# A top-256 selection by bitwise search on ScalarE in place of VectorE's rounds, and a reordered head of the first paired chunk

## The chip, the cores and the metric

One core of a Trainium2 chip. The metric is the device time of one execution in microseconds (us). The engines of a core run their own instruction lists and wait for each other by semaphores: TensorE (PE, matmuls into PSUM), VectorE (DVE), ScalarE (ACT), GpSimd (POOL) and SyncE (SP, which issues most DMAs here).

## The reference

Two layers of a decoder trunk on 1024 tokens of width 1024, all in float32. Layer 0 is a sparse attention beside a gated MLP over positions, layer 1 a convolution module; each is followed by an MLP with a squared ReLU and hidden width 4096. The part that the change touches is the selection of keys: for each query the 256 highest of its causal scores are kept, and ties go to the lower index.

```python
logits = jnp.einsum('bqhe,bse->bqhs', qib, ki32)
score = jnp.einsum('bqh,bqhs->bqs', wib, jax.nn.relu(logits))
score = jnp.where(causal[None], score, -jnp.inf)
_, idx = lax.top_k(score, topk)          # topk = 256, queries in blocks of 128
att = jnp.einsum('bqhd,bqkd->bqhk', qb, k_sel) * (HEAD_DIM ** -0.5)
...
def channel_mixer(x, g_norm, w1, w2):
    h = rms_norm(x, g_norm)
    return x + jnp.square(jax.nn.relu(h @ w1)) @ w2
```

## The kernel before, in words

Every product is made in float32 accuracy from three matmuls of parts: each operand is split into a high part, rounded to the engine's fp32r form, and a low part, the rest. A *unit* is a 128-row block of weights against 512 tokens: 8 k slices of 3 matmuls. For a unit, SP loads the block into one of two `raw` slots, ACT makes the high part (`split_main`, L1808), POOL the low part (L1433), and PE multiplies; the splits run three units ahead of PE.

The order of work is written out by hand for each engine. It goes: projection and first attention (to 290 us), output projection of the first 512 tokens (to 334), the first MLP on these tokens (`ff0` half 0, three chunks of 16 units, 334 to 598), attention of the other tokens (to 711), their output projection (to 752), then products in a Strassen-like form for the MLP of both halves ("paired" chunks), the convolution module and the second MLP.

*The MLP stage of 334 to 598 us.* A chunk is 8 up units and 8 down units; u counts the units from 0 to 47. For an up unit DVE applies ReLU and the norm (`relu_scaled`, L2854), ACT squares it (`hidden_hi`: L2087 and L2089), and POOL makes the low part of the result (`hidden_lo`, L1603), which the first down unit reads, k by k. ACT's order in an up unit is the split for unit u+3, then `hidden_hi` of u; POOL's is the same. For a down unit DVE adds the residual (L2664).

*The selection.* The scores of query tile t are 128 x 128(t+1). DVE takes out the eight highest of each row by MAX8 (`late_topk`, L2474) and replaces them by a mark (MATCH_REPLACE8, L2472); 32 such rounds make 256. In this stage DVE does tiles 4 and 5 together (32 rounds), then 6 and 7 (19 rounds), then 6 alone (13). Tile 7's last 13 rounds lie in the slots of the second attention (`LATE_SLOTS`). DVE turns the marks of tile 4 into an additive mask (`mask`, L2540), POOL those of tiles 5, 6 and 7 (L1556), and the attention's DVE step (L2552) adds the mask to the logits, ACT takes exponentials (L1865), PE transposes them (L1069).

*The head of the first paired chunk, from 752 us.* Products are numbered g, each is half a unit; four with one v share activations, two share a weight pair. Each needs the high and low parts of a weight pair (`split_weights`, `low_weights`) and of an activation pair (`split_activations`, `low_activations`), of which some are sums of blocks (`sum_weights`, L2743 and L2745, and `sum_activations`, L2776). The norm of the second 512 tokens comes from PE's `mean_of`, ACT's `root_of` and DVE's `norm_of`, and `normalise_second` applies it. POOL makes the low parts of the first weight pairs and of the first activations. SP saves 2 MB of the second input to memory (`keep_second_input`, L930) after the fourth load of a weight pair (L964).

Of the kernel before, what the change touches and what calls it, by code (L numbers as in the profile page):

```python
# [22 lines left out]
ALU = mybir.AluOpType  # L23
# [93 lines left out]
assert sum(LATE_SLOTS.values()) == 2 * (ROUNDS - ROUNDS_67)  # L117


def late_groups_at(u, end):  # L120

    cost = [sum(t + 1.5 for t in tiles) for tiles in LATE_GROUPS]
    at = [sum(cost[:n + 1]) * end / sum(cost) for n in range(len(cost))]
# [4 lines left out]
LATE_STEPS += [(7, take) for _ in range(ROUNDS - ROUNDS_67) for take in range(2)]  # L128
# [133 lines left out]
EARLY_PAIRS = 4 - SOLO0  # L262
TERMS = 7
# [184 lines left out]
def build(nc, x_t, positions, inv_freq, weights, gains, g_head, g_vb, w_s, b_s, w_dw, out_t):  # L448
    with ExitStack() as ctx:
# [114 lines left out]
        rms_second, _ = put("rms_second", at, [P, HALF])  # L564
        b_first, _ = put("b_first", 16 * KB, [P, 2, 4, HALF], F32R)
# [87 lines left out]
        q_split = sem("q_split")  # L653
        late_mask = sem("late_mask")
# [208 lines left out]
        def _(sp):  # L863
# [74 lines left out]
            def pair_loads(session):  # L938

                for n in range(SESSION_LOADS[session], SESSION_LOADS[session + 1]):  # L940
# [24 lines left out]
                    if session == 0 and nth == W_SLOTS - 1:  # L965
                        keep_second_input()
# [74 lines left out]
        def _(pe):  # L1041
# [372 lines left out]
        def _(pool):  # L1414
# [128 lines left out]

            def split_queries(t):
# [17 lines left out]

            def first_low_activations(v, z):
                pool.wait_ge(b_hi, 2 * v + z + 1)
                pool.wait_ge(b_lo, 2 * v + z)
                T(b_halves(v, z, 1), b_source(v, z), b_halves(v, z, 0).bitcast(F32), ALU.subtract).then_inc(b_lo, 1)
# [56 lines left out]
            for name, half, _, count in STAGES:  # L1623
# [62 lines left out]
        def _(act):  # L1686
# [391 lines left out]

            def mlp(stage, half, hidden, following):
                first, ups = FIRST[stage, half], UPS[stage, half]  # L2080
                for q in chunks_of(stage):
                    def hidden_hi(i, r):
# [16 lines left out]
                    units(first + 16 * q, 8, both(hidden_hi, squares), unrolled=squares is not None,  # L2099
# [16 lines left out]
                    units(first + 16 * q + 8, 8, job, mean=mean)  # L2116
# [65 lines left out]
            def pair_splits(session):  # L2182

                first, end = SESSION[session], SESSION[session + 1]
                for m in range(first // 2, first // 2 + W_AHEAD // 2):
                    if session or m:
                        split_weights(m)
                    if session == 0 and m:
                        split_activations(1, m - 1)
                for g in range(first, end):  # L2190
                    v, p = g // 4 + 1, g % 4
                    if g == 2:
                        root_of("ff0_1")
# [4 lines left out]
                    if p in (1, 2) and v >= first // 4 + 2 and 4 * v < end:  # L2198
# [74 lines left out]
        def _(dve):  # L2273
# [203 lines left out]

            def topk_maxima(z, tiles, done):
# [63 lines left out]
            def attention_slot(a, half=0):  # L2542
# [6 lines left out]
                if t > 4 and h == 0:  # L2549
                    dve.wait_ge(late_mask, t - 4)  # L2550
# [19 lines left out]
                if a in LATE_SLOTS:  # L2570
                    late_topk(LATE_SLOTS[a])
# [145 lines left out]
            def low_activations(v, z):  # L2717
                dve.wait_ge(b_hi, 2 * v + z + 1)
                if v == 2:
                    dve.wait_ge(b_lo, 4)  # L2720
# [3 lines left out]
            def low_weights(m):  # L2724
                dve.wait_ge(w_hi, m + 1)
                if m == 4:
                    dve.wait_ge(w_lo, 4)
# [101 lines left out]
            def mlp(stage, half, following):  # L2829
# [15 lines left out]
                for q in chunks_of(stage):  # L2845
# [21 lines left out]
                    if (stage, half) == ("ff0", 0):  # L2867
                        residual = add_residual(down, half)
                        for r in range(16):
# [7 lines left out]
                            for tiles in late_groups_at(u, 16 * SOLO0 - 2):  # L2877
                                late_topk(2 * len(tiles))
                            if u == 16 * SOLO0 - 2:
# [261 lines left out]
```

## Time and profile before

| | us |
|---|---|
| median of 3 runs | 2074.3 (2073.2 to 2074.98) |
| the profiled execution | 2077.41 |
| its span | 2075.7 |
| PE busy | 2035.8 (98%) |
| DVE busy | 1609.7 (78%) |
| ACT busy | 972.6 (47%) |
| POOL busy | 878.5 (42%) |

The times of rows come from the profiled execution and count from the start of its span. A busy share is a mean over stages that have different limits, so the stage at hand has to be looked at: the view of windows gives the busy time of each engine in a stretch, the view of waits how long an engine stood and what released it, the timeline single instructions, and the view by line and form the mean duration of one kind. A timeline row has start, duration, engine, line, operation, output and inputs, count, and in brackets the idle time before it with its releaser. TensorE's granted clock is given as a share of full speed (1.00 is 2.4 GHz, 0.50 is 1.2 GHz).

### The profile page before, as it was taken

The page shows a single profiled execution, that of the slowest core. Times are in us where ns is not written, and L with a number is a line of the kernel's source. Part 1 is how long each engine was busy: PE and PEld are TensorE (multiplying, and loading weights), DVE is VectorE, ACT ScalarE, POOL GpSimd, SP SyncE. Part 2 cuts the span into 40 slices and gives each one's busy share as a digit, 9 for nine tenths or more (in the row PEclk, how much of TensorE's full clock was granted, in tenths as well). Part 3 has the DMA queues.
Part 4 walks back from the last instruction along what each step waited for, and adds up shares of the span by engine and source line. Part 5 has one row for each costly group of instructions (what it writes and reads, how often), then busy time and mean ns, then how long its engine had stood idle before and what let it go on. Part 6 is the DMA issues. An engine that isn't in the chain of part 4 may idle for free.

```text
span 2075.7 us, 28415 instructions
## 1 busy us (share of the span) xinstructions
PE 2035.8 (98%) x9594; PEld 1701.9 (82%) x9594; DVE 1609.7 (78%) x2314; ACT 972.6 (47%) x1420; POOL 878.5 (42%) x565
## 2 busy tenths in 40 slices
PE   8999899999989999999999999999999999999999
PEld 7788788888879877888888888888888888888887
DVE  6698758999988367976888744889963587979877
ACT  6644665332336546443323255444365346463562
POOL 5865674654551140026556456857664700000000
PEclk9999999999999999999999999999999999999999
DMA  5221022323221154323232322323353453434433
GB/s 214 93 70 62 30 83 104 120 92 102 73 71 44 63 180 152 132 72 102 94 101 94 98 92 93 102 100 133 123 187 96 162 208 117 163 132 140 151 126 122
DMA packets 83044, 233.12 MB, mean 112 GB/s; under 512 B 7648, under 2 KB 8032, under 8 KB 81376
## 3 DMA queue, kind: packets, MB, share of 16 engines
q1 hardware_dynamic: 79312, 225.09, 32.2%
q10 hardware_dynamic: 3600, 6.32, 0.8%
q8 instruction: 77, 1.26, 0.2%
q14 instruction: 55, 0.45, 0.1%
HBM read 214.60 MB, written 16.78 MB: 111 GB/s over the span
## 4 chain that ended last, share of the span: by engine, by line
PE 84%; DVE 6%; issue 4%; POOL 4%; ACT 1%; DMA 1%; DVEq 0%; ACTq 0%; POOLq 0%; SPq 0%
PE psum L1044 17%; PE psum L1046 17%; PE psum L1045 17%; PE psum L1376 8%; PE psum L1378 8%; PE psum L1377 8%; PE psum L1219 2%; PE psum L1069 2%; DVE small L2474 1%; DVE score L2472 1%; POOL w_buf L1433 1%; DVE psum L2688 1%; PE psum L1195 1%; PE psum L1126 1%; PE psum L1343 0%
## 5 line engine op out<-in xcount | busy, mean ns | idle before, releaser
L1433 POOL TENSOR_TENSOR w_buf<-raw,w_buf 128x1024 fp32r<-128x1024 f32 x218 | 530.5, 2435 | 480.1 <-ACT w_buf L1808 458.5
L1808 ACT ACTIVATE w_buf<-raw 128x1024 fp32r<-128x1024 f32 x204 | 214.6, 1053 | 247.3 <-PE psum L1046 179.9
L1376 PE MATMUL psum<-hid_buf,w_buf 128*128 128x512 f32 x784 | 306.6, 391 | 6.3 <-DVE hid_buf L2721 6.3
L1377 PE MATMUL psum<-hid_buf,w_buf 128*128 128x512 f32 x784 | 306.2, 391 | 0.0
L1378 PE MATMUL psum<-hid_buf,w_buf 128*128 128x512 f32 x784 | 306.2, 391 | 0.0
L1044 PE MATMUL psum<-hid_buf,w_buf 128*128 128x512 f32 x768 | 299.9, 390 | 0.0
L1046 PE MATMUL psum<-hid_buf,w_buf 128*128 128x512 f32 x768 | 299.1, 389 | 0.0
L1045 PE MATMUL psum<-hid_buf,w_buf 128*128 128x512 f32 x768 | 299.0, 389 | 0.0
L1044 PE MATMUL psum<-h_buf,w_buf 128*128 128x512 f32 x768 | 298.8, 389 | 0.0
L1045 PE MATMUL psum<-h_buf,w_buf 128*128 128x512 f32 x768 | 298.8, 389 | 0.0
L1046 PE MATMUL psum<-h_buf,w_buf 128*128 128x512 f32 x768 | 298.8, 389 | 0.0
L2688 DVE SCALAR_TENSOR_TENSOR psum<-y_buf,wdw,psum 128x512 f32<-128x512 f32 x435 | 294.9, 751 | 0.0
L1376 PEld LDWEIGHTS psum<-hid_buf,w_buf 128*128 128x128 f32 x784 | 147.9, 189 | 38.2 <-issue 4.5
L1377 PEld LDWEIGHTS psum<-hid_buf,w_buf 128*128 128x128 f32 x784 | 148.0, 189 | 30.8
L1378 PEld LDWEIGHTS psum<-hid_buf,w_buf 128*128 128x128 f32 x784 | 147.9, 189 | 30.8
L1046 PEld LDWEIGHTS psum<-hid_buf,w_buf 128*128 128x128 f32 x768 | 144.2, 188 | 30.2
L1044 PEld LDWEIGHTS psum<-h_buf,w_buf 128*128 128x128 f32 x768 | 144.1, 188 | 30.1
L1045 PEld LDWEIGHTS psum<-hid_buf,w_buf 128*128 128x128 f32 x768 | 144.3, 188 | 29.8
L1045 PEld LDWEIGHTS psum<-h_buf,w_buf 128*128 128x128 f32 x768 | 144.1, 188 | 29.9
L1044 PEld LDWEIGHTS psum<-hid_buf,w_buf 128*128 128x128 f32 x768 | 144.2, 188 | 29.8
L1046 PEld LDWEIGHTS psum<-h_buf,w_buf 128*128 128x128 f32 x768 | 144.1, 188 | 29.9
L2472 DVE MATCH_REPLACE8 score<-small,score 128x640 f32<-128x640 f32 (+3 forms) x128 | 129.5, 1027 | 0.0
(341 smaller groups left out, 3590.5 us busy)
## 6 DMA issues: line engine op xcount, KB each, us to landing
raw<-weights SPq DMA_DIRECT2D x298, 512.0 KB, 3.5
w_more<-weights SPq DMA_DIRECT2D x66, 512.0 KB, 4.4
xt<-x_t SPq DMA_DIRECT2D x2, 2048.0 KB, 8.1
x_early<-xt SPq DMA_DIRECT2D x2, 2048.0 KB, 8.2
h_first<-x_early SPq DMA_DIRECT2D x2, 2048.0 KB, 8.7
out_t<-xt SPq DMA_DIRECT2D x16, 256.0 KB, 2.0
x_in<-x_t SPq DMA_DIRECT2D x12, 256.0 KB, 6.5
m_kept<-m_ring ACTq DMA_DIRECT2D x12, 256.0 KB, 2.0
```

What stands on the lines that cost most here:

```text
L1044: nc.tensor.matmul(acc, lhs_hi, rhs_hi, start=first, stop=False)
L1045: nc.tensor.matmul(acc, lhs_hi, rhs_lo, start=False, stop=False)
L1046: return nc.tensor.matmul(acc, lhs_lo, rhs_hi, start=False, stop=last)
L1069: tr = nc.tensor.transpose(dst, src, ident[:])
L1219: mm = nc.tensor.matmul(psum[:, 7, h * HD:(h + 1) * HD], slot(pt_buf, a, P * (t + 1))[:, b * P:(b + 1) * P], v_tok[:, b, :], start=(b == 0 ...
L1376: nc.tensor.matmul(acc, hi, b_split(v, 0, j), start=start, stop=False, skip_group_check=True)
L1377: nc.tensor.matmul(acc, hi, b_split(v, 1, j), start=False, stop=False, skip_group_check=True)
L1378: mm = nc.tensor.matmul(acc, lo, b_split(v, 0, j), start=False, stop=j == 3, skip_group_check=True)
L1433: nc.gpsimd.tensor_tensor(dst_lo, src, dst_hi.bitcast(F32), ALU.subtract).then_inc(done, 1)
L1808: nc.scalar.activation(w_buf[:, 0, :, slot * P:(slot + 1) * P], raw[:, slot % 2], ACT.Copy).then_inc(hi_up, 1)
L2472: ins = V.match_replace(out=s, in_to_replace=top8[t % 2], in_values=s, imm_value=TAKEN)
L2688: ins = V.scalar_tensor_tensor(out=c_buf[:, ct, :] if k == CONV - 1 else acc, in0=yflat(ct, k), scalar=wdw[:, ct, k:k + 1], in1=acc, op0=A ...
```

## The change

The top 256 of tiles 6 and 7 are no longer found by rounds. For each row the kernel searches the bits of the 256th highest value: first its sign, then whether it is zero or large, then seven exponent bits and 23 mantissa bits. A step counts on ACT how many scores lie above a candidate (a Sign over the whole row with a summing output), for both tiles, and updates the candidate by operations on one column, each round of which waits for the one before. There are 33 steps, one in each unit u of the stage with u mod 16 other than 6 and 7, behind `hidden_hi` of that unit. `select_found` on DVE then finds the exact value, counts the ties to be kept by a scan, and writes the additive mask; it runs in u = 39 for tile 6 and u = 43 for tile 7. DVE's rounds on tiles 4 and 5 are spread over u up to 45, and POOL masks tile 5 alone. The constants are written by POOL's memsets early, and a DVE scan of 23 elements makes the powers of two ahead of the stage.

In the head of the first paired chunk the save of the second input goes behind the twelfth pair load, the mean on PE behind product 0, POOL keeps the low parts of weight pairs 0 and 3 alone, and DVE and ACT run in another order.

```diff
-ROUNDS_67 = 19
-LATE_GROUPS = [(4, 5)] * ROUNDS + [(6, 7)] * ROUNDS_67 + [(6,)] * (ROUNDS - ROUNDS_67)
-LATE_SLOTS = {**{a: 1 for a in range(34, 55) if a not in (42, 50)}, **{a: 2 for a in (36, 37, 43, 45, 51, 53, 54)}}
+LATE_GROUPS = [(4, 5)] * ROUNDS
+SOUGHT = (6, 7)
+EXPONENTS = (64, 32, 16, 8, 4, 2, 1)
+SEARCH_AT = {u: sum(1 for at in range(16 * SOLO0) if at % 16 not in (6, 7) and at < u) for u in range(16 * SOLO0)
+             if u % 16 not in (6, 7)}
+SELECT_AT = (16 * SOLO0 - 9, 16 * SOLO0 - 5)
...
-                    if session == 0 and nth == W_SLOTS - 1:
+                    if session == 0 and nth == 3 * W_SLOTS - 1:
                         keep_second_input()
...
-                    if g == 2:
+                    if g == 1:
                         mean_of("ff0_1", sum_lo)
...
                         split_queries(t)
-                        mask(t)
+                        if t not in SOUGHT:
+                            mask(t)
                     units(first, 8, last=True)
-                    for m in range(3):
-                        first_low_weights(m)
-                    for z in range(2):
-                        first_low_activations(1, z)
+                    first_low_weights(0)
+                    pool.wait_ge(w_lo, 3)
                     first_low_weights(3)
...
+            def search_step(n):
+                def count(scale, bias):
+                    def op(z):
+                        x = score[SOUGHT[z]]
+                        return nc.scalar.activation((sign_out, strict)[z][:, 0:x.shape[1]], x[:], ACT.Sign, scale=scale(z), bias=bias(z),
+                                                    accum_out=of(z, SUM_))
+                    both_tiles(op)
+                    tiles_done()
+
+                def test(bias, dst=TEST):
+                    both_tiles(lambda z: small(z, of(z, dst), of(z, SUM_), ACT.Sign, bias=bias(z)))
+                    tiles_done()
...
+                elif n < 3 + len(EXPONENTS):
+                    at = n - 3
+                    count(lambda z: of(z, SIDES + at), lambda z: of(z, CAND))
+                    test(lambda z: of(z, CUT))
+                    both_tiles(lambda z: small(z, of(z, FACTOR), of(z, TEST), ACT.Relu))
+                    tiles_done()
+                    both_tiles(lambda z: small(z, of(z, FACTOR), of(z, FACTOR), ACT.Identity, 2.0 ** EXPONENTS[at] - 1.0,
+                                               const(CONST_ONE)))
+                    tiles_done()
+                    both_tiles(lambda z: small(z, of(z, CAND), of(z, CAND), ACT.Copy, of(z, FACTOR)))
...
+                    j = n - 3 - len(EXPONENTS)
+                    count(lambda z: of(z, SIDE), lambda z: of(z, CAND))
+                    test(lambda z: of(z, CUT))
+                    if j < MANTISSA - 1:
+                        both_tiles(lambda z: small(z, of(z, CAND), of(z, STEPS + j + 1), ACT.Identity, of(z, TEST),
+                                                   of(z, CAND)))
...
+                link(V.scalar_tensor_tensor(out=above, in0=x, scalar=col(SIDE), in1=more.broadcast_to([P, n]), op0=ALU.mult,
+                                            op1=ALU.is_lt, accum_out=col(SUM_)))
...
+                link(V.tensor_scalar(above, x, low, None, ALU.is_gt, ALU.add, accum_out=col(SUM_)))
+                link(V.tensor_scalar(need, col(SUM_), -1.0, float(TOPK), ALU.mult, ALU.add))
+                link(V.tensor_scalar(ties, x, low, None, ALU.is_equal))
+                link(V.tensor_tensor_scan(order, find_consts[:, CONST_ONE:CONST_ONE + 1].broadcast_to([P, n]), ties, 0.0, ALU.mult, ALU.add))
+                link(V.scalar_tensor_tensor(out=order, in0=order, scalar=need, in1=ties, op0=ALU.is_le, op1=ALU.mult))
+                link(V.scalar_tensor_tensor(out=x, in0=order, scalar=-1.0, in1=above, op0=ALU.add, op1=ALU.add))
+                link(V.tensor_scalar(x, x, NEG, None, ALU.mult))
...
                 if session == 0:
                     split_sums("ff0_1")
-                    sum_weights((2 + W_AHEAD) // 2)
+                    low_weights(1)
                     norm_of("ff0_1", rms_second)
+                    low_activations(1, 0)
+                    low_weights(2)
+                    low_activations(1, 1)
                     for k in range(4):
                         normalise_second(k, rms_second)
+                    sum_weights(4)
+                    for z in range(2):
+                        sum_activations(2, z)
```

ACT's order in the up units of the first MLP stage, before, from the first hidden block on:

```order
L2087 ACTIVATE s_ring<-t_ring 128x512
L2089 ACTIVATE hid_buf<-s_ring 128x512
L1808 ACTIVATE w_buf<-raw 128x8x128
L2087 ACTIVATE s_ring<-t_ring 128x512
L2089 ACTIVATE hid_buf<-s_ring 128x512
L1808 ACTIVATE w_buf<-raw 128x8x128
```

And after, one up unit with an exponent step (L1823 is the split, L2200 and L2202 the hidden block, L2120 the counts, L2112 and L2113 the operations on one column):

```order
L1823 ACTIVATE w_buf<-raw 128x8x128
L2200 ACTIVATE s_ring<-t_ring 128x512
L2202 ACTIVATE hid_buf<-s_ring 128x512
L2120 ACTIVATE sign_out,find<-score_87,find 128x896
L2120 ACTIVATE strict,find<-score_89,find 128x1024
L2113 ACTIVATE find<-find 128x1 x2
L2112 ACTIVATE find<-find 128x1 x2
L2113 ACTIVATE find<-find,find_consts 128x1 x2
L2112 ACTIVATE find<-find 128x1 x2
L1823 ACTIVATE w_buf<-raw 128x8x128
```

Between the hidden block of one unit and the split for a later one there now stand two counts and four pairs of operations on one column.

DVE's order in the head of the first paired chunk, before, from the split of the sums for the mean on:

```order
L2290 CAST sum_hi<-psum 128x512
L2291 TENSOR_TENSOR sum_lo<-psum,sum_hi 128x512
L2743 TENSOR_TENSOR w_kept_134<-raw 128x1024
L2298 TENSOR_TENSOR psum<-psum,root 128x512
L2299 SCALAR_TENSOR_TENSOR psum<-psum,root 128x512
L2300 SCALAR_TENSOR_TENSOR rms_second<-psum,root 128x512
L2780 TENSOR_TENSOR h_second<-h_second,rms_second 128x512 x4
L2728 TENSOR_TENSOR w_buf<-w_kept_134,w_buf 128x2x4x128
L2743 TENSOR_TENSOR w_kept_134<-w_more 128x1024
L2776 TENSOR_TENSOR b_kept<-h_second,h_first 128x1024 x2
L2935 TENSOR_TENSOR pair_hid<-psum,pair_hid 128x512
```

And after, from the same place (L2873 is `low_weights`, L2866 `low_activations`, L2888 `sum_weights`, L2925 `normalise_second`, L2921 `sum_activations`):

```order
L2409 CAST sum_hi<-psum 128x512
L2410 TENSOR_TENSOR sum_lo<-psum,sum_hi 128x512
L2873 TENSOR_TENSOR w_buf<-raw,w_buf 128x2x4x128
L2417 TENSOR_TENSOR psum<-psum,root 128x512
L2418 SCALAR_TENSOR_TENSOR psum<-psum,root 128x512
L2419 SCALAR_TENSOR_TENSOR rms_second<-psum,root 128x512
L2866 TENSOR_TENSOR hid_buf<-h_first,hid_buf 128x1024
L2873 TENSOR_TENSOR w_buf<-w_more,w_buf 128x2x4x128
L2866 TENSOR_TENSOR hid_buf<-h_first,hid_buf 128x1024
L2925 TENSOR_TENSOR h_second<-h_second,rms_second 128x512 x4
L2888 TENSOR_TENSOR w_kept_134<-raw 128x1024
L2921 TENSOR_TENSOR b_kept<-h_second,h_first 128x1024 x2
```

The first sum of weights, which stood ahead of the norm, stands behind it and behind the normalisation, and the low parts of two weight pairs and of two activations, before on POOL, stand between.

## Rows read from the trace of the kernel before

**Rows 1.** The waits of PE over the whole span: total, times, longest in us

```profile
PE psum L1376 <- DVE hid_buf L2721: 6.3, 2, 4.1
```

**Rows 2.** Windows, first up units: length, busy PE, PEld, DVE, ACT, POOL, clock, DMA, GB/s

```profile
347.00:385.00 38.00, 38.00 (x170) 31.42 (x169) 38.00 (x69) 17.42 (x24) 28.41 (x16) 1.00 0.43 152
```

**Rows 3.** Timeline of ACT at the first hidden block of the MLP stage

```profile
346.70 0.63 ACT L2087 ACTIVATE s_ring<-t_ring 128x512 f32<-128x512 f32 x1 [2.95 <-DVE t_ring L2854]
347.44 0.63 ACT L2089 ACTIVATE hid_buf<-s_ring 128x512 fp32r<-128x512 f32 x1
347.98 1.05 ACT L1808 ACTIVATE w_buf<-raw 128x1024 fp32r<-128x1024 f32 x1
```

**Rows 4.** ACT by line and form: busy us, mean ns, idle before and releasers

```profile
L1865 ACT ACTIVATE p_buf<-s_buf,small 128x896 f32<-128x896 f32 x8 | 8.3, 1043 | 9.0 <-DVE small L2552 9.0
L1865 ACT ACTIVATE p_buf<-s_buf,small 128x1024 f32<-128x1024 f32 x8 | 9.2, 1149 | 10.6 <-DVE small L2552 10.4 <-PE psum L1069 0.3
L1865 ACT ACTIVATION_READ_ACCUMULATOR p_buf<-s_buf,small 128x1 f32 x48 | 9.1, 189 | 0.0
L1924 ACT ACTIVATE u_ring<-y_buf,wdw 128x512 f32<-128x512 f32 x22 | 15.8, 717 | 9.7 <-POOL c_buf L1576 9.7
L1719 ACT ACTIVATE junk<-gain 128x8 f32<-128x8 f32 x1 | 0.2, 208 | 2.0 <-DMA gain<-gains 2.0
```

**Rows 5.** Timeline of ACT: two operations, the second reading the first's output

```profile
91.03 0.69 ACT L1765 ACTIVATE qz<-psum,small 128x512 f32<-128x512 f32 x1
91.75 0.60 ACT L1767 ACTIVATE psum<-qz 128x512 f32<-128x512 f32 x1
```

**Rows 6.** Timeline of POOL at the end of the first up block

```profile
379.60 2.42 POOL L1433 TENSOR_TENSOR w_buf<-raw,w_buf 128x1024 fp32r<-128x1024 f32 x1
382.24 1.30 POOL L1603 TENSOR_TENSOR hid_buf<-s_ring,hid_buf 128x512 f32 x1 [0.23 <-ACT hid_buf L2089]
```

**Rows 7.** Timeline of PE: first down unit, k 6 and 7; start of the second attention

```profile
383.11 0.39 PE L1044 MATMUL psum<-hid_buf,w_buf 128*128 128x512 f32 x1
383.79 0.40 PE L1044 MATMUL psum<-hid_buf,w_buf 128*128 128x512 f32 x1
...
602.63 0.77 PE L1069 MATMUL psum<-ident,p_buf 128*128 128x128 f32 x5 [4.14 <-ACT p_buf L1865]
```

**Rows 8.** Windows at the start of the second attention

```profile
602.00:608.00 6.00, 5.37 (x27) 5.01 (x28) 3.02 (x6) 3.17 (x8) 0.38 (x1) 0.72 0.00 0
```

**Rows 9.** DVE by line and form

```profile
L2474 DVE MAX8 small<-score 128x8 f32<-128x896 f32 x32 | 35.0, 1093 | 1.0
L2526 DVE RECIPROCAL small<-small 128x8 f32<-128x8 f32 x8 | 1.6, 199 | 1.4 <-ACT p_buf L1865 1.4
```

**Rows 10.** Timeline of DVE at the end of the MLP stage

```profile
558.34 0.42 DVE L2510 TENSOR_SCALAR q_stack<-q_tok 128x512 fp32r<-128x512 f32 x1
...
599.60 1.15 DVE L2540 TENSOR_SCALAR score<-score 128x640 f32<-128x640 f32 x1
600.79 0.82 DVE L2552 CUSTOM_DVE_ANT_0 s_buf<-psum,score 128x640 f32<-128x640 f32 x1
```

**Rows 11.** The waits in the second attention, 600 to 712 us

```profile
DVE s_buf L2552 <- POOL score L1556: 2.9, 1, 2.9
```

**Rows 12.** Timeline of DVE in the head of the first paired chunk

```profile
754.88 0.69 DVE L2291 TENSOR_TENSOR sum_lo<-psum,sum_hi 128x512 fp32r<-128x512 f32 x1
763.49 2.29 DVE L2743 TENSOR_TENSOR w_kept<-raw 128x1024 f32<-128x1024 f32 x1 [7.93 <-DMA raw<-weights]
767.88 2.53 DVE L2780 TENSOR_TENSOR h_second<-h_second,rms_second 128x512 f32<-128x512 f32 x4
773.23 2.35 DVE L2776 TENSOR_TENSOR b_kept<-h_second,h_first 128x1024 f32<-128x1024 f32 x2
```

**Rows 13.** Timeline of PE: first matmul of product 4 and of product 16

```profile
763.53 0.39 PE L1376 MATMUL psum<-hid_buf,w_buf 128*128 128x512 f32 x1
806.30 0.39 PE L1376 MATMUL psum<-hid_buf,w_buf 128*128 128x512 f32 x1
```

More of the change, by code:

```diff
@@ L110 @@
 STEPS_01 = 2 * (LEFT_OUT + ROUNDS)
-ROUNDS_67 = 19
-LATE_GROUPS = [(4, 5)] * ROUNDS + [(6, 7)] * ROUNDS_67 + [(6,)] * (ROUNDS - ROUNDS_67)
-LATE_SLOTS = {**{a: 1 for a in range(34, 55) if a not in (42, 50)}, **{a: 2 for a in (36, 37, 43, 45, 51, 53, 54)}}
-assert sum(LATE_SLOTS.values()) == 2 * (ROUNDS - ROUNDS_67)
+LATE_GROUPS = [(4, 5)] * ROUNDS
+SOUGHT = (6, 7)
+EXPONENTS = (64, 32, 16, 8, 4, 2, 1)
+MANTISSA = 23
+TINY = 2.0 ** -126
+SEARCH_STEPS = 3 + len(EXPONENTS) + MANTISSA
+SEARCH_AT = {u: sum(1 for at in range(16 * SOLO0) if at % 16 not in (6, 7) and at < u) for u in range(16 * SOLO0)
+             if u % 16 not in (6, 7)}
+SELECT_AT = (16 * SOLO0 - 9, 16 * SOLO0 - 5)
+assert SEARCH_STEPS <= sum(u < SELECT_AT[0] - 2 for u in SEARCH_AT)
 def late_groups_at(u, end):
-    cost = [sum(t + 1.5 for t in tiles) for tiles in LATE_GROUPS]
-    at = [sum(cost[:n + 1]) * end / sum(cost) for n in range(len(cost))]
+    at = [(n + 1) * end / ROUNDS for n in range(ROUNDS)]
     return [tiles for tiles, when in zip(LATE_GROUPS, at) if u < when <= u + 1]
 LATE_STEPS = [(t, take) for tiles in LATE_GROUPS for take in range(2) for t in tiles]
-LATE_STEPS += [(7, take) for _ in range(ROUNDS - ROUNDS_67) for take in range(2)]
 def late_step_before(n):
@@ L262 @@
 EARLY_PAIRS = 4 - SOLO0
+SEARCH_CONSTS = ([0.0, -0.5, 1.0, -TINY, -4.0] + [P * (t + 1) - 511.5 for t in SOUGHT] + [2.0 ** -s for s in EXPONENTS])
+CONST_ZERO, CONST_HALF, CONST_ONE, CONST_TINY, CONST_FOUR, CONST_POS = range(6)
+CONST_EXP = CONST_POS + len(SOUGHT)
+CONST_MAN = CONST_EXP + len(EXPONENTS)
+SUM_, TEST, SIDE, CUT, CAND, FACTOR, KEPT, SIDES, STEPS = 0, 1, 2, 3, 4, 5, 6, 8, 16
 TERMS = 7
@@ L2077, in pre, with of, const, both_tiles @@
                                 swish_of(k // 4, k % 4)
+            def of(z, at, width=1):
+                return find[:, z, at:at + width]
+            def const(at, width=1):
+                return find_consts[:, at:at + width]
+            def both_tiles(op):
+                for z in range(2):
+                    op(z).then_inc(act_chain, 1)
+                chain[0] += 2
+            def tiles_done():
+                act.wait_ge(act_chain, chain[0])
+            def small(z, dst, src, func, scale=1.0, bias=None):
+                if bias is None:
+                    return nc.scalar.activation(dst, src, func, scale=scale)
+                return nc.scalar.activation(dst, src, func, scale=scale, bias=bias)
@@ L2081, in mlp, with search, job @@
                 for q in chunks_of(stage):
+                    def search(at):
+                        def job(i, r):
+                            u = 16 * q + at + 4 * i + r
+                            if u in SEARCH_AT and SEARCH_AT[u] < SEARCH_STEPS:
+                                search_step(SEARCH_AT[u])
+                        return job if (stage, half) == ("ff0", 0) else None
                     def hidden_hi(i, r):
@@ L2098, in mlp @@
                         squares = conv_squares(0)
-                    units(first + 16 * q, 8, both(hidden_hi, squares), unrolled=squares is not None,
+                    units(first + 16 * q, 8, both(hidden_hi, squares, search(0)),
+                          unrolled=squares is not None or (stage, half) == ("ff0", 0),
                           mean=None if q or (stage, half) == ("ff0", 1) else name_of(stage, half))
@@ L2115, in mlp @@
                     mean = "conv0" if q == chunks_of(stage)[-1] and (stage, half) == ("ff0", 1) else None
-                    units(first + 16 * q + 8, 8, job, mean=mean)
+                    units(first + 16 * q + 8, 8, both(job, search(8)), mean=mean, unrolled=(stage, half) == ("ff0", 0))
             def keep_second(g):
@@ L2184, in pair_splits @@
                 first, end = SESSION[session], SESSION[session + 1]
-                for m in range(first // 2, first // 2 + W_AHEAD // 2):
-                    if session or m:
+                if session:
+                    for m in range(first // 2, first // 2 + W_AHEAD // 2):
                         split_weights(m)
-                    if session == 0 and m:
-                        split_activations(1, m - 1)
+                else:
+                    split_weights(1)
+                    root_of("ff0_1")
+                    split_activations(1, 0)
+                    split_weights(2)
+                    split_activations(1, 1)
                 for g in range(first, end):
                     v, p = g // 4 + 1, g % 4
-                    if g == 2:
-                        root_of("ff0_1")
                     if g > first and copied(g - 1):
@@ L2197, in pair_splits @@
                         seed(stage_of(g), p)
-                    if p in (1, 2) and v >= first // 4 + 2 and 4 * v < end:
+                    if session == 0 and g == 4:
+                        split_activations(2, 0)
+                        split_activations(2, 1)
+                    if p in (1, 2) and v >= first // 4 + 2 + (session == 0) and 4 * v < end:
                         split_activations(v, p - 1)
@@ L2965, in pair_sums @@
                         normalise_second(2 * g - 5, rms_second)
-                    if v >= first // 4 + 2 and 4 * v < end:
+                    if v >= first // 4 + 2 + (session == 0) and 4 * v < end:
                         if p == 0 and PRODUCTS[v][1] in B_SUMS:
```

95 lines of the change are left out of this document (83 added, 12 removed).

## The prediction

> **What bounds the kernel now.** I read the page's busy shares first: TensorE (PE) is busy for 98% of the span, so little can be won where it never stops, and much can be lost. The waits of PE come next: few are long, and two touch the change, 6.3 us for VectorE's low halves in the first paired chunk [rows 1], and a stop at the start of the second attention, to which term 2 comes. The windows over the first MLP stage then show PE without a gap and VectorE (DVE) busy all the time, while ScalarE (ACT) is busy for 17.42 of 38 us [rows 2]. The change moves work from the one to the other, in a stage where PE does not wait. So inside this stage nothing can be gained, and I looked for two things: whether ACT and GpSimd (POOL) still deliver in time there, and what the head and the attention behind it get back.
>
> **What ACT has to do, a unit at a time.** A unit is 24 matmuls, 5.44 us (the first matmuls of two k stand 0.69 apart [rows 7], eight k make a unit). In an up unit ACT splits a weight block and makes one hidden block. Start to start this takes 346.70 to 347.98, 1.28 us, for the hidden block, and 1.05 less an overlap of 0.09 for the split (a 0.63 is followed after 0.54), 0.96 [rows 3]: 2.24 of 5.44.
>
> A search step adds two wide counts and rounds of tiny dependent ones. The counts by the nearest rows: 1.04 and 1.15 for 896 and 1024 elements with a bias operand and a sum, 0.19 for the second sum's read (the first lies beside the next count), and 0.09 for a scale operand more (717 against 632 ns for the same shape without operands [rows 3, 4]): 2.47. A tiny operation: the nearest row is 208 ns for 128x8 [rows 4]; two in a row overlap by about 0.10, and a dependent one starts 0.03 after the end of the one before [rows 5], so a round of two is 0.21 + 0.21 - 0.10 + 0.03 = 0.35, with one operand 0.51, with two 0.67. An exponent step (four rounds) is then 4.35, a mantissa step (two) 3.66, the first two 3.69 and 3.33. Bounds: a tiny operation could cost half of that row (step 3.3) or a third more (5.0).
>
> **Term 1, the first block of eight up units: +8.3 us.** It holds six steps: 3.69 + 3.33 + 4 x 4.35 = 24.4 us. From 347.98 ACT also has seven splits (6.7) and seven hidden blocks (9.0), together 40.1: the hidden block of unit 7 is ready at 388.1. POOL is behind by more, since it must do split, hidden, split, hidden (2.42 + 1.30 twice, 7.4) from the moment the second last split is there, 3.5 earlier: 392.1. Before, that last low half was ready at 383.54, and PE's first down unit took it at 383.79 [rows 6, 7]. PE waits 392.1 - 383.8 = 8.3, in pieces over the starts and the late k of that unit. Bounds: nothing up to 14; at 3.4 us a step ACT falls behind by only 0.2 us a unit and recovers in units 6 and 7, which carry no step.
>
> **Term 2, the clock after it: +1.7.** After the stop of 4.14 us at the second attention the granted clock fell to a mean of 0.72 over 6 us, a loss of 0.28 x 6 = 1.7 us [rows 7, 8]. I charge it once; 0 to 3.4 (two falls).
>
> **Term 3, the later blocks: +1.5.** In the second chunk six steps of 3.66 make an up unit 5.90 against 5.44, 2.8 us behind after six; ACT recovers in the two free units, POOL's 3.7 us of a unit not wholly: +1.2 (0 to 3.5). The third has five steps and three free units: 0. Ahead of the stage DVE waits for the constants and scans 23 elements before the norm, some 0.3.
>
> **Term 4, the two selections: +0.5.** Each is seven wide and nine tiny linked operations. Wide: three with two inputs, the scan and the counting compare at the rate of MAX8, 1.09 for 896; the two plain ones at 0.42 for 512, so 0.74 [rows 9, 10]. Tile 6: 5 x 1.09 + 2 x 0.74 + 9 x 0.20 + 16 gaps of 0.04 = 9.4; tile 7 by the same rates 10.4. The scan stands in no row; I bound it by the plain rate (0.74) and by a double MAX8 (2.2), and take MAX8 as the nearest. The first selection lies in unit 39, ahead of the split of the next queries, which PE takes two units (10.88) later: 0.75 + 9.4 + 1.15 + 0.1 - 10.88 = +0.5 (0 to 4). The second lies in unit 43. From that unit's end on PE (576.7, four units before the end of unit 47) DVE has three residual additions (0.60), three rounds on tiles 4 and 5 (2 x 1408 elements at MAX8's rate, 3.4), a residual, the mask 1.19 and the scores 0.82 [rows 10]: 14.6 + 10.4 ends at 601.7, where the row of before ends at 601.61. So I expect the stop of 4.14 to stay (the plain rate would take off 1.1; if the plain operations run as slowly as the mask at 599.60, 1.80 ns an element, 1.8 is added).
>
> The Trainium skill, page "DVE: opcode table, instruction layouts, handler registers and perf-mode slots", section "6. Datapath and trigger behaviour", says that the built-in scan feeds a result back to an earlier stage and runs at half throughput. No trace row here shows a wide scan; by that sentence the two selections would be 1.1 and 1.25 longer.
>
> **Term 5, the second attention: -1.7.** The 26 steps of tile 7's selection leave its slots, and two masks leave POOL. The mask wait of 2.9 us on DVE [rows 11] was partly covered for PE; I count 0.7 of it, and 1.0 for the pauses of PE that follow on those steps (0.7 to 2.5 together).
>
> **Term 6, the head of the first paired chunk: -5.3.** Before, the 2 MB save of the second input stood behind the fourth pair load on SP's queue, and DVE waited 7.93 us for the load behind it, with the norm queued behind that wait. Product 4 began at 763.53 and product 16 at 806.30 [rows 12, 13]: 42.8 us for twelve products of 2.72 (half a unit), 10.1 lost. After, the save is eight loads later and the norm does not stand behind a load. The mean, one product earlier, costs PE 0.8, since its split ends at 755.57 [rows 12] and product 1 could start at 754.9 (three products and the mean's two matmuls of 0.23 before 763.53). But DVE takes over five low halves from POOL. From 755.6 to the second low half of the activations of products 12 to 15 it has 21 operations of 1024 elements at 1.15, 15 of 512 at 0.64 [rows 12] and some 1.8 of waiting for the root: 35.5, so 791.1 to 791.4. PE, without a wait until there, would start product 12 at 786.1 and want that half at 787.5: it waits some 4.0, and product 16 starts at 801.0 instead of 806.3. Bounds: 0 to 8. The cover that the moved save needs is four further slots of the loads; if it is gone, a pair load of the following products comes late by up to the 7.9 that DVE waited.
>
> **Sum.** 8.3 + 1.7 + 1.5 + 0.5 - 1.7 - 5.3 = +5.0. The profiled execution took 2077.41 (span 2075.7), so 2082.4 for a profiled one; it lies 3.1 above the median 2074.3, and on that median the forecast is 2079.3 us.
>
> **Rivals.**
> - *The steps fit (faster).* If a step costs 3.4 us or less, terms 1 and 2 and the 1.2 of term 3 vanish: 0.8 - 7.0 = -6.2, 2068.1. For it: only the tiny operations decide, and no row shows a chain of them. Against it: the counts alone take 2.47 of the 3.2 that a unit leaves. If the stop at the attention shrinks too, 2063.
> - *The steps are dearer.* At 5.0 us on average term 1 grows by 6 x 0.9 = 5.6, there are two clock falls (+1.7), and the second chunk is later by a further 2.3: 2088.9. For it: each tiny round waits for the one before.
> - *The head's wait only moves.* If DVE reaches the low halves of product 12 more than 5 us later than I counted, term 6 is nothing: 2084.6. For it: DVE was busy from 763 on in the head, and gets POOL's splits on top. Against it: 7.93 us of pure waiting go.
> - *A scan at twice MAX8's time.* Selections of 10.5 and 11.6: 1.1 on the queries and 1.2 on the attention's start, +2.3, 2081.6. The page cited above would have it so; the rows neither.
>
> **How the numbers follow.** Chances: the forecast 0.40 (own range 2073 to 2085), the steps fit 0.31, dearer steps 0.12, the head's wait moves 0.10, the slow scan 0.07. A measurement of this kernel tells 0.2%, 4.1 us, from no change, so faster is below 2070.2 and slower above 2078.4. The forecast gives 0.14 to the same and 0.26 to slower; steps that fit 0.24 to faster and 0.07 to the same; the scan 0.02 and 0.05; dearer steps and the moved wait all to slower: 0.24, 0.23, 0.53. The range 2066 to 2089 reaches from steps that fit with a little of the stop gone to dearer steps.
>
> **What would show it.** Term 1: PE waits at the first down unit of the stage for POOL's low halves, 8 us in all, and ACT busy without a pause from 347 to 388; two counts from start to the first tiny operation 2.5, an exponent step 4.35. Term 2: a clock of 0.5 for some 3 us after it. Term 4: selections of 9.4 and 10.4, and a stop of about 4 us before the second attention's exponentials. Term 6: no wait of DVE for a load in the head, PE's longest wait before product 12, and product 16 some 37 us after product 4 (764.3 to 801.0). I am wrong if PE does not wait in the first down unit, if the attention starts without a stop, or if product 16 comes at the same distance as before.

## The result and the profile after

The changed kernel takes 2095.28 us (median of 4 runs, 2093.9 to 2095.55) against 2074.64 for the kernel before (4 runs): a ratio of 1.0098, with a 95% interval of 1.0085 to 1.0111. It is slower by 20.6 us. The forecast was slower by 5.0, with a range that ended at 2089, so the sign was right and the size was not. The profiled execution took 2095.29 (span 2093.6), 17.9 more than the profiled one of before, which lies 2.8 above the median of its kernel; the table below compares these two executions and so adds up to 17.9.

Both traces hold the same 9594 matmul records, almost all in the same order, so the start of one matmul can be compared with the start of the same one before. How far it lies behind, and what each stretch adds:

| stretch, by the time in the trace before | shift at its end | it adds | forecast |
|---|---|---|---|
| up to the first up units (347) | -1.45 | -1.45 | +0.3 |
| first block of up units and its down units (390) | +8.00 | +9.45 | +10.0 (terms 1, 2) |
| second chunk (474) | +9.27 | +1.27 | +1.2 (term 3) |
| queries of tile 4, first down units of the third chunk (566.6) | +14.72 | +5.45 | +0.5 (term 4) |
| from there to the first exponentials of the attention (602.63) | +23.74 | +9.0 | 0 (term 4) |
| second attention (700) | +20.80 | -2.94 | -1.7 (term 5) |
| head of the first paired chunk (740 to 806.3) | +17.52 | -3.28 | -5.3 (term 6) |
| the rest | +17.9 | +0.4 | 0 |

The first line is no effect of the change. It lies before the first search step, and in later kernels with the same code there it was anything from -1.8 to +0.4. It is the clock: over 217 to 223 us, behind a stop of 1.68 that both kernels have, the granted clock had a mean of 0.72 before (for a part of it 0.50, the lower level of 1.2 GHz), a loss of 0.28 x 6 = 1.7, and 1.00 after; in experiment 7, which has the code of after there, it was 0.72 again. The 0.3 of term 3 ahead of the stage does not show: from 290 to 347 the shift stays between -1.39 and -1.45.

The fifth line is a difference of two things: up to unit 47 the second selection adds 13.3, a stop of 11.4 and a low clock behind it (a mean of 0.60 over 618 to 623), and 4.3 come back where the stop of 4.14 [rows 7] falls away.

The waits of PE in the trace after (total, times, longest, in us) show the same places. They answer to [rows 1]:

```profile
PE psum L1213 <- issue: 11.4, 1, 11.4
PE psum L1062 <- POOL hid_buf L1619: 6.2, 3, 3.4
PE psum L1087 <- DVE q_stack L2660: 3.7, 1, 3.7
PE psum L1394 <- DVE hid_buf L2866: 3.2, 2, 1.7
```

The second line is the overloaded first block, as forecast (5.3 of it; the rest is the second chunk); the first and third are new stops in places where a selection stands just ahead on DVE; the wait for the exponentials (4.14 us before) is no longer among them.

*The search.* One exponent step on ACT in the trace after:

```profile
364.06 0.63 ACT L2202 ACTIVATE hid_buf<-s_ring 128x512 fp32r<-128x512 f32 x1
364.60 1.12 ACT L2120 ACTIVATE sign_out<-score,find 128x896 f32<-128x896 f32 x1
365.63 0.18 ACT L2120 ACTIVATION_READ_ACCUMULATOR sign_out<-score,find 128x1 f32 x1
365.72 1.23 ACT L2120 ACTIVATE strict<-score,find 128x1024 f32<-128x1024 f32 x1
366.85 0.18 ACT L2120 ACTIVATION_READ_ACCUMULATOR strict<-score,find 128x1 f32 x1
367.07 0.48 ACT L2113 ACTIVATE find<-find 128x1 f32<-128x1 f32 x2
367.58 0.30 ACT L2112 ACTIVATE find<-find 128x1 f32<-128x1 f32 x2
367.91 0.48 ACT L2113 ACTIVATE find<-find,find_consts 128x1 f32<-128x1 f32 x2
368.42 0.48 ACT L2112 ACTIVATE find<-find 128x1 f32<-128x1 f32 x2
368.93 1.06 ACT L1823 ACTIVATE w_buf<-raw 128x1024 fp32r<-128x1024 f32 x1
```

From 364.60 to 368.93 are 4.33 us (4.35 in the forecast); the counts take 2.47, as worked out. ACT goes without a pause from 347 to 386.6, and PE stops at the start and at the late k of the first down unit, where [rows 7] had it run at 383.11 and 383.79:

```profile
379.09 0.50 PE L1062 MATMUL psum<-hid_buf,w_buf 128*128 128x512 f32 x1 [0.82 <-POOL w_buf L1451]
386.84 0.79 PE L1062 MATMUL psum<-hid_buf,w_buf 128*128 128x512 f32 x1 [3.38 <-POOL hid_buf L1619]
390.37 0.79 PE L1062 MATMUL psum<-hid_buf,w_buf 128*128 128x512 f32 x1 [1.89 <-POOL hid_buf L1619]
```

*The second selection.* DVE beside POOL, in the trace after, both timelines cut to what matters:

```profile
594.72 0.15 DVE L2608 TENSOR_SCALAR find<-find 128x1 f32<-128x1 f32 x1
594.90 2.22 DVE L2609 SCALAR_TENSOR_TENSOR find<-find 128x1 f32<-128x1 f32 x1
...
598.86 2.04 DVE L2615 TENSOR_TENSOR find<-find 128x1 f32<-128x1 f32 x1
600.93 0.16 DVE L2616 TENSOR_TENSOR find<-find 128x1 f32<-128x1 f32 x1
...
603.09 2.69 DVE L2621 TENSOR_SCALAR equal<-score,find 128x1024 f32<-128x1024 f32 x1
605.81 2.29 DVE L2622 TENSOR_TENSOR_SCAN sign_out<-find_consts,equal 128x1024 f32<-128x1024 f32 x1
608.13 1.28 DVE L2623 SCALAR_TENSOR_TENSOR sign_out<-sign_out,find,equal 128x1024 f32<-128x1024 f32 x1
609.46 3.24 DVE L2624 SCALAR_TENSOR_TENSOR score<-sign_out,strict 128x1024 f32<-128x1024 f32 x1
612.73 0.98 DVE L2625 TENSOR_SCALAR score<-score 128x1024 f32<-128x1024 f32 x1
```

```profile
594.71 2.39 POOL L1451 TENSOR_TENSOR w_buf<-raw,w_buf 128x1024 fp32r<-128x1024 f32 x1 [2.12 <-ACT w_buf L1823]
597.42 3.46 POOL L1451 TENSOR_TENSOR w_buf<-raw,w_buf 128x1024 fp32r<-128x1024 f32 x1 [0.32 <-ACT w_buf L1823]
602.83 2.40 POOL L1451 TENSOR_TENSOR w_buf<-raw,w_buf 128x1024 fp32r<-128x1024 f32 x1 [1.95 <-ACT w_buf L1823]
608.25 3.36 POOL L1451 TENSOR_TENSOR w_buf<-raw,w_buf 128x1024 fp32r<-128x1024 f32 x1 [3.03 <-ACT w_buf L1823]
```

An operation on one column takes 2.04 us at 598.86 and its like, right after it, 0.16. The long ones end with a subtraction of POOL: 597.12 with 597.10, 600.90 with 600.88; the one at 609.46 ends 1.1 us after POOL's at 611.61, and takes 1.22 by itself (experiment 3). The whole selection takes 19.0 us (594.72 to 613.71), the first one 12.65 (563.24 to 575.89); the forecast had 10.4 and 9.4. In the first, two operations with two inputs met subtractions of POOL:

```profile
563.42 2.12 DVE L2609 SCALAR_TENSOR_TENSOR find<-find 128x1 f32<-128x1 f32 x1
565.76 1.96 DVE L2612 SCALAR_TENSOR_TENSOR strict<-score,find 128x896 f32<-128x896 f32 x1
```

```profile
563.11 2.41 POOL L1451 TENSOR_TENSOR w_buf<-raw,w_buf 128x1024 fp32r<-128x1024 f32 x1
565.46 1.31 POOL L1619 TENSOR_TENSOR hid_buf<-s_ring,hid_buf 128x512 f32 x1
```

Against 0.16 and 1.15 for their like without POOL they lose 2.8 us, so that 9.9 would be left.

What stands behind the selection on DVE, and PE's stop:

```profile
613.75 0.69 DVE L2811 TENSOR_TENSOR xt<-xt,psum 128x512 f32<-128x512 f32 x1
...
617.66 0.68 DVE L2811 TENSOR_TENSOR xt<-xt,psum 128x512 f32<-128x512 f32 x1
```

```profile
606.70 0.39 PE L1064 MATMUL psum<-hid_buf,w_buf 128*128 128x512 f32 x1
618.44 0.76 PE L1213 MATMUL psum<-k_t,q_t 128*128 128x512 f32 x1 [11.36 <-issue]
```

The view names no releaser ("issue"), but in the code the scores ahead of unit 47 wait for a PSUM bank that a residual addition has to read (`unit_read`), and that addition ends at 618.34. In experiment 3 the addition ends at 609.86 and these scores start at 609.96, 0.10 later as here. PE stopped here, before unit 47, and not, as I had reckoned, behind it. In the trace before, the same two rows stand 0.47 apart, the addition ending at 591.70:

```profile
591.02 0.68 DVE L2664 TENSOR_TENSOR xt<-xt,psum 128x512 f32<-128x512 f32 x1
592.17 0.39 PE L1195 MATMUL psum<-k_t,q_t 128*128 128x512 f32 x1
```

### The profile page after: what moved, and what is told of

It reads as the page before. It is cut to its first block, busy times and chain, and to the rows that moved or that the text cites. A ratio compares the mean times of both kernels' runs of the same rounds, so it can differ in the third digit from the quotient of the medians.

```text
span 2093.6 us, 28349 instructions
## 1 busy us (share of the span) xinstructions
PE 2036.9 (97%) x9594; PEld 1699.8 (81%) x9594; DVE 1505.7 (72%) x2163; ACT 1093.5 (52%) x1726; POOL 865.5 (41%) x573
## 4 chain that ended last, share of the span: by engine, by line
PE 82%; issue 4%; DVE 4%; POOL 2%; ACT 1%; POOLq 0%; DVEq 0%; ACTq 0%
PE psum L1062 16%; PE psum L1063 16%; PE psum L1064 16%; PE psum L1394 8%; PE psum L1396 8%; PE psum L1395 8%; PE psum L1237 3%; PE psum L1087 2%; PE psum L1361 1%; PE psum L1365 1%; PE psum L1363 1%; POOL hid_buf L1619 1%; PE psum L1213 1%; POOL w_buf L1451 1%; PE psum L1214 1%
## 5 line engine op out<-in xcount | busy, mean ns | idle before, releaser
L1823 ACT ACTIVATE w_buf<-raw 128x1024 fp32r<-128x1024 f32 x204 | 215.0, 1054 | 198.5 <-PE psum L1064 126.4
L2811 DVE TENSOR_TENSOR xt<-xt,psum 128x512 f32<-128x512 f32 (+1 forms) x96 | 65.7, 685 | 129.6 <-PE psum L1064 124.2
```

Of the source, the lines that this page charges most:

```text
L1823: nc.scalar.activation(w_buf[:, 0, :, slot * P:(slot + 1) * P], raw[:, slot % 2], ACT.Copy).then_inc(hi_up, 1)
L2811: V.tensor_tensor(x, x, psum[:, r, :], ALU.add).then_inc(unit_read, 1)
```

## The experiments

**1. The head alone, in the kernel before** (save behind the twelfth load, mean behind product 0, the new orders of POOL, ACT and DVE):

```diff
-                    if session == 0 and nth == W_SLOTS - 1:
+                    if session == 0 and nth == 3 * W_SLOTS - 1:
...
-                    if g == 2:
+                    if g == 1:
...
-                    sum_weights((2 + W_AHEAD) // 2)
+                    low_weights(1)
                     norm_of("ff0_1", rms_second)
+                    low_activations(1, 0)
+                    low_weights(2)
+                    low_activations(1, 1)
```

> The kernel before with the reordered head alone (save behind the twelfth pair load, mean behind product 0, the new orders of POOL, ACT and DVE). Theory: the head gives 4.1 us, as the distance between the two traces shrinks by that much between products 1 and 16, and it gives them by itself: 2074.6 - 4.1 = 2070.5. Rival: what shrinks there is the shift that the earlier stages left (a late start absorbed by some slack), and the head alone gives less than 1 us: 2074.

Measured 2072.63 against 2075.39, ratio 0.9987 (0.9977 to 0.9997): 2.8 us faster, 0.6 to 4.8 by the interval. In its trace the stretch from 740 to 806.3 gives 3.3 us, as it does in the changed kernel. The head gains by itself, and the rival, under 1 us, falls by the trace; the interval alone only just leaves it room. It is less than the 4.1 expected, since the mean, a product earlier, takes back 0.9 before product 4.

**2. The save alone:** only the first of these lines.

> The kernel before with the 2 MB save moved behind the twelfth pair load and nothing else. If the order of DVE, ACT and POOL is what pays, VectorE's wait of 7.9 us for the load goes, but what is gained of the head's 10.1 us is less than 2 us: 2072.6 or more. If the load was the whole matter, this alone gives what the whole head gives: 2070.5 or less.

Measured 2076.24 against 2075.39, ratio 1.0002 (0.9993 to 1.0012): no difference. In its trace DVE still waits 5.71 us for the load, and its next long operation then takes 4.71 beside POOL:

```profile
758.94 1.95 DVE L2743 TENSOR_TENSOR w_kept<-raw 128x1024 f32<-128x1024 f32 x1 [5.71 <-DMA raw<-weights]
762.99 4.71 DVE L2780 TENSOR_TENSOR h_second<-h_second,rms_second 128x512 f32<-128x512 f32 x4
```

The expectation that the wait would go was wrong. The load in question can be issued only when POOL has made the low part that is read from the same slot: that ends at 755.08 here and at 757.44 before, and the load is issued at 755.11 and 757.46. It lands 3.7 us later here and 5.9 before, so the save cost it 2.2 of the 7.9. The place of the save alone pays nothing; what pays is the new order of the engines' work, though no run has that order with the save in its old place.

**3. POOL kept quiet beside the second selection** (the low parts of the weights split in the last eight down units are left out; the counts of the semaphores stay):

```diff
+                    if (stage, half) == ("ff0", 0) and q == chunks_of(stage)[-1]:
+                        with pool.Fori(0, 2) as i:
+                            for r in range(4):
+                                pool.wait_ge(hi_up, 32 + first + 16 * q + 8 + 4 * i + r + AHEAD + 1)
+                                pool.sem_inc(lo_up, 1)
+                        continue
                     units(first + 16 * q + 8, 8, last=(stage, half) == ("ff1", 1))
```

> The changed kernel, where GpSimd leaves out the low parts of the weights split in the last eight down units of the first MLP stage (their products miss the low part; the semaphores are still counted). Theory (VectorE's selection instructions are held while GpSimd's subtraction runs): the second selection shrinks from 19.0 to some 11.5 us, the stop of 11.4 us before unit 47 to 4, and the time to 2087 or less. Rival (linked operations on one column, and wide ones with a broadcast operand, are slow by themselves): the selection stays at 18 to 19 us and the time at 2094 to 2096.

One run, 2086.89. The same selection in its trace, the same operations as above:

```profile
594.59 0.16 DVE L2615 SCALAR_TENSOR_TENSOR find<-find 128x1 f32<-128x1 f32 x1
...
596.49 0.16 DVE L2621 TENSOR_TENSOR find<-find 128x1 f32<-128x1 f32 x1
...
598.85 0.75 DVE L2627 TENSOR_SCALAR equal<-score,find 128x1024 f32<-128x1024 f32 x1
599.63 2.29 DVE L2628 TENSOR_TENSOR_SCAN sign_out<-find_consts,equal 128x1024 f32<-128x1024 f32 x1
601.96 1.28 DVE L2629 SCALAR_TENSOR_TENSOR sign_out<-sign_out,find,equal 128x1024 f32<-128x1024 f32 x1
603.28 1.22 DVE L2630 SCALAR_TENSOR_TENSOR score<-sign_out,strict 128x1024 f32<-128x1024 f32 x1
604.53 0.69 DVE L2631 TENSOR_SCALAR score<-score 128x1024 f32<-128x1024 f32 x1
```

It takes 10.8 us in place of 19.0, and PE's stop before unit 47 shrinks from 11.4 to 3.2:

```profile
PE psum L1087 <- DVE q_stack L2666: 3.7, 1, 3.7
PE psum L1213 <- issue: 3.2, 1, 3.2
```

The first selection, which still has POOL beside its start, stays as it was, and so does its stop of 3.7. So 8.2 us of the second stop are POOL's work beside DVE's. In this run the second selection adds 5.05 up to unit 47, and with the 4.3 that come back there only 0.8 in all, against 9.0 in the changed kernel. The operations that are slow without POOL are the two scans alone, 2.29 here and 2.02 for 896 elements, near the double MAX8 that stood in the forecast as a bound.

**4. The selections in the attention's slots.** Each is cut into nine pieces, one in a slot, from 34 to 54, where POOL does little and where the masks are not yet needed.

```diff
-SELECT_AT = (16 * SOLO0 - 9, 16 * SOLO0 - 5)
+SELECT_PARTS = [(0, 1, 2), (3,), (4, 5, 6, 7, 8), (9,), (10, 11), (12,), (13,), (14,), (15,)]
+SELECT_SLOTS = {a: [(0, n)] for n, a in enumerate((34, 35, 36, 37, 38, 39, 41, 43, 44))}
+SELECT_SLOTS.update({a: [(1, n)] for n, a in enumerate((45, 46, 47, 48, 49, 51, 52, 53, 54))})
...
+                for z, part in SELECT_SLOTS.get(a, ()):
+                    select_found(z, part)
```

> The changed kernel with the two selections cut into nine pieces each and laid into slots 34 to 54 of the second attention, where GpSimd hardly works, in place of units 39 and 43. Theory (the selections cost 5.5 us at the queries and 13.1 at unit 47, and nothing but their place and GpSimd's work makes them that dear): both stops go, and the stop before the first exponentials too; the attention takes back 1 to 3 us: 2076 to 2079. Rival (the pieces hold up the attention slots as much as they held up the MLP, since VectorE sets the pace there): 2085 or more.

Measured 2078.67 against 2075.39, ratio 1.0014 (1.0005 to 1.0024). Both stops are gone from its trace, and the one before the first exponentials too; what it loses to the kernel before is 3.3 us, where the changed kernel loses 20.6.

**5. The search thinned out as well:** it goes into all down units up to u = 45, and into few up units.

```diff
+SEARCH_UNITS = [u for u in range(16 * SOLO0 - 2) if u % 16 >= 8 or u in (0, 2, 4, 16, 17, 18, 20, 32, 33, 34, 36)]
+SEARCH_AT = {u: n for n, u in enumerate(SEARCH_UNITS)}
```

> The kernel with the selections in the attention's slots, and the 33 search steps in all down units up to u = 45 and in only 3, 4 and 4 of the up units of the three blocks (u = 0, 2, 4, 16, 17, 18, 20, 32, 33, 34, 36). Theory (six steps in one block of up units make ACT and POOL late): the waits for POOL's low halves at the first down units, worth 9.3 us with the clock in the first chunk and 1.2 in the second, go: 2078.7 - 10.5 = 2068, and this version is faster than the kernel before. Rival (a step in every down unit delays the weight splits there, 4.35 + 0.96 of 5.44 us, so that PE waits for w_buf instead): 2074 or more.

Measured 2068.04 against 2074.92, ratio 0.9967 (0.9954 to 0.9979): 6.9 us faster than the kernel before. The windows over the first up units and the down units after them (length, busy time of PE, PEld, DVE, ACT, POOL, clock), in its trace; [rows 2] has the up units before:

```profile
345.00:383.00 38.00, 38.00 (x169) 31.48 (x168) 21.29 (x38) 30.79 (x59) 28.82 (x16) 1.00 0.44 153
383.00:428.00 45.00, 45.00 (x201) 37.27 (x200) 25.90 (x45) 39.82 (x102) 19.65 (x9) 1.00 0.33 98
```

and in the trace of the changed kernel over the first up units and the stop behind them:

```profile
347.00:388.00 41.00, 36.56 (x157) 29.19 (x155) 19.51 (x35) 37.95 (x87) 24.25 (x14) 0.98 0.36 123
384.00:396.00 12.00, 7.27 (x22) 5.40 (x23) 3.94 (x7) 9.12 (x19) 9.04 (x6) 0.72 0.41 131
```

ACT does 39.82 us of work in 45 of down units and PE does not wait; over the whole MLP stage the distance to the kernel before stays within 0.1 us. What mattered in the first block was not how much the search takes but in which units it stands. In the changed kernel the clock has a mean of 0.72 over the 12 us of the stop and what follows it.

**6. The low part of weight pair 3 on DVE** in place of POOL, on top of this, since four normalisations take 4.69 us where the kernel before has 2.53 [rows 12].

```diff
                     first_low_weights(0)
-                    pool.wait_ge(w_lo, 3)
-                    first_low_weights(3)
...
                         normalise_second(k, rms_second)
+                    low_weights(3)
```

> As the one before it, and in the head of the first paired chunk VectorE instead of GpSimd makes the low part of weight pair 3. Theory (four normalisations take 4.69 instead of 2.53 us because GpSimd's subtraction runs beside them): VectorE loses 1.15 and gains 2.16, products 12 and 13 wait 1.0 us less: 2067. Rival (VectorE's order, not GpSimd, sets these products' waits, and one more operation makes them longer): 2069 to 2070.

Measured 2068.36 against 2074.92, no difference from the one before it. In the trace the normalisations take 2.49 and product 16 starts 37.6 us after product 4 in place of 38.6, the 1.0 us that was expected. The waits at product 12 kept their length (1.5 and 1.7): PE comes there 1.1 earlier, mainly because its stop before product 8 (0.54) is gone and that before product 9 fell from 1.13 to 0.86. A gain of 1.0 us is below what the times of these runs can tell.

**7. No selection at all** (the scores of tiles 6 and 7 are added without a mask):

```diff
-                            if u in SELECT_AT:
-                                select_found(SELECT_AT.index(u))
```

> The changed kernel with the two selections left out (the scores of tiles 6 and 7 are added without a mask; the search is still made). Theory: both stops go, 2095.3 - 18.6 = 2076.7, and as much less as the pieces cost in the attention's slots, 1 to 2 us: 2075 to 2077 where the pieces in the slots gave 2078.7. Rival (the stops belong to the rounds and the mask of tiles 4 and 5): 2085 or more.

One run, 2079.06: above the 2075 to 2077 expected. Both stops are gone from its trace, from 474 to 597 the distance to the kernel before does not change (+11.5), and the rival falls. Its trace began the MLP stage 1.9 us later than that of the changed kernel, most of it the early fall of the clock named above. From 602.63 to 752 (by the trace before) it gives back 2.95 us, and the kernel with the pieces in the slots 1.55: by these two executions the pieces cost 1.4 there.

## Why the prediction was wrong

The step that failed is term 4, the price of the two selections: +0.5 in the sum, 14.5 on the chip (5.45 at the queries, 9.0 at unit 47). Two things were off in it, and the first weighs far more: of the 9.0, 8.2 are the hold by POOL and 0.8 the path.

*Durations.* The sum of the operations was near where POOL is quiet, 10.4 forecast for the second and 10.8 in experiment 3, in part by luck: the scan was 1.0 dearer than I took it and the others together 0.6 cheaper. What POOL does at the same time stands nowhere in term 4; all I had was a plain operation that took longer than its like (the mask at 599.60), put in as a bound of 1.8 us on two of the wide ones. But every operation of the two selections with two inputs from SBUF that met a subtraction of POOL, one of a single column too, was held for what was left of it, or held POOL's where it came first; a wide one with one input was held too (2.69 in place of 0.75). With 16 operations in a chain, several meet one. The Trainium skill, page "SBUF — State Buffer", section "Who interferes with whom", states that a VectorE instruction with two SBUF inputs contends with a GpSimd instruction that reads SBUF, and that whichever comes second is blocked until the first is done. The traces agree (2.04 against 0.16 us for one kind of operation on one column; POOL's own subtraction 3.46 in place of 2.39 where DVE came first). MAX8 and MATCH_REPLACE8, which were in this place before, kept their time beside POOL: in the trace before, a MAX8 took 1.09 us at 588.71 and a MATCH_REPLACE8 1.07 at 590.02, with a subtraction of POOL from 588.58 to 590.98, and 1.09 and 1.08 without one at 586.17 and 587.49. Their rate says nothing of what POOL does to other operations. The scan I took at MAX8's rate (1.09 and 1.25); it takes 2.02 and 2.29. The rival of the slow scan was near in its price, and what the Trainium skill says in "DVE: opcode table, instruction layouts, handler registers and perf-mode slots", section "6. Datapath and trigger behaviour", half throughput, agrees with these rows: 128 elements more cost 0.27 us in the scan and 0.13 in a SCALAR_TENSOR_TENSOR.

*What waits behind it.* The first selection of 12.65 in place of 9.4 moves the queries by 3.2, from 0.5 to the 3.7 measured, and the granted clock after the stop (a mean of 0.72 over 576 to 582) makes up the rest of the 5.45; of the 3.2, 2.8 are POOL's hold. For the second I followed DVE to the mask and the first exponentials. Two residual additions stand behind it earlier, and PE needs the second of them for a PSUM bank before unit 47, so a late selection stops PE a unit earlier than I had looked. By the forecast's own durations that addition would have ended at 595.7, 3.5 us after PE came to these scores at 592.17; experiment 3 shows a stop of 3.2.

The terms of the search held. Term 1: PE waited at the unit and k that were named, and the last k began 8.0 us later (8.3). Term 2: behind it the low clock adds 1.4 (1.7); with term 1 the stretch adds 9.45 (10.0). Term 3: 1.27 for the second chunk (1.2).

Term 5: -2.94 (-1.7), in which the clock's recovery, that lay behind the stop at the attention before [rows 8], is now ahead of it. That recovery differs between executions: over 602 to 608 the clock had a mean of 0.72 before, 0.65 in experiment 1 and 1.00 in experiment 2, all with the same code there, and from 602.63 to 700 these two add +0.9 and -1.5 to the trace before. So one trace of each kernel tells this term to some 2 us, and its agreement is no test.

Term 6: -3.28 (-5.3). Product 16 starts 38.6 us after product 4 (I had 37). The missing part is near what four normalisations lose beside POOL, 2.2 us (4.69 in place of 2.53), the mechanism of term 4 again; experiment 6 takes them to 2.49 and the distance to 37.6, with one operation more on DVE. Two things in the term's reasoning were off: the save was 2.2 of the 7.93 that DVE waited (experiment 2), and not all of the 10.1 us lost before was waiting. PE's stops there were 4.1 and 2.2, both at product 8, and over 776 to 790 the granted clock had a mean of 0.63; in the changed kernel no stop in the head is longer than 1.7, and the clock over them, 796 to 812, is 1.00. A part of the gain is the clock that no longer falls; with the save alone it still does (0.68 over 774 to 790, as before).

What stays open is why the clock falls behind the same stop in some executions and not in others.

## What to carry to other kernels

A chain of small VectorE operations costs the sum of its parts only where GpSimd is quiet: before moving work to VectorE that has two inputs from SBUF, or wide TENSOR_SCALARs, look at what GpSimd does in that stretch, and charge each operation that meets it with the rest of GpSimd's instruction. An idle engine's slack is counted per unit of the pipeline that it also feeds, not per stage: ScalarE was busy for 46% of the first up units, and six steps there stopped PE, while three there and the others in down units cost nothing (experiment 5). And of a long job on an engine, follow every later instruction of it to the bank or buffer that it frees, not only to its own result.

## What the runs showed of the hardware

In the selections a SCALAR_TENSOR_TENSOR on one column took 0.16 us alone and up to 2.22 beside a POOL subtraction, while a TENSOR_SCALAR on one column took 0.15 in both cases; of a TENSOR_SCALAR the wide form was held (2.69 against 0.75 us for 1024 elements). An fp32 scan took 2.02 and 2.29 us for 896 and 1024 elements, 1.8 times a SCALAR_TENSOR_TENSOR of that width (1.15 and 1.28). A dependent pair of ScalarE operations on one column costs 0.33 to 0.51 us, near what was worked out from 128x8.
